# A hybrid convolution and sparse attention layer: a projection of norms moved, the norm spread by transposes, three buffers for probabilities, and other orders for four engines

**Profile.** How to read it: one execution, slowest core, us unless ns; L and a number is a source line. 1 busy time by engine, 2 the same in 40 slices (tenths; PEclk the granted TensorE clock), 3 DMA queues, 4 the chain that set the end, 5 groups by cost and what they waited for, 6 DMA issues and landing times.

```text
span 216.5 us, 2783 instructions; the slowest of 8 cores (212.7 to 216.5 us)
## 1 busy us (share of the span) xinstructions
PE 189.7 (88%) x948; PEld 156.8 (72%) x948; DVE 130.1 (60%) x319; ACT 124.8 (58%) x210; POOL 118.5 (55%) x66
## 2 busy tenths in 40 slices
PE   7889999479999999998069999998999999589970
PEld 7667888168888888885058888998788886468850
DVE  0437601679559759887997582580437572893534
ACT  3557768794444554463765363433369893874640
POOL 1034000030793999566099992029544898999550
PEclk9999999999999999999859988998889999979996
DMA  4999999938236859460640048763656567833002
GB/s 104 283 304 341 333 337 308 316 100 250 39 111 210 238 178 232 69 207 11 122 159 0 3 159 285 234 193 102 204 183 201 191 200 228 243 106 100 0 0 97
DMA packets 13726, 37.77 MB, mean 174 GB/s; under 512 B 2176, under 2 KB 4608, under 8 KB 13712
## 3 DMA queue, kind: packets, MB, share of 16 engines
q1 hardware_dynamic: 13568, 37.34, 56.4%
q10 hardware_dynamic: 144, 0.26, 0.3%
HBM read 34.38 MB, written 0.52 MB: 161 GB/s over the span
## 4 chain that ended last, share of the span: by engine, by line
PE 49%; DVE 12%; DMA 10%; ACT 9%; SPq 8%; issue 5%; POOL 3%; POOLq 1%; DVEq 1%; ACTq 0%
PE banks L539 11%; PE banks L541 11%; PE banks L540 11%; DMA wraw<-units 10%; PE banks L612 7%; ACT junk_high L889 4%; SPq L388 4%; POOL wlo L470 3%; PE banks L753 3%; PE banks L742 2%; SPq L370 2%; PE banks L766 2%; DVE ge L1124 2%; DVE cand L1126 2%; ACT whi L798 1%
## 5 line engine op out<-in xcount | busy, mean ns | idle before, releaser
L470 POOL TENSOR_TENSOR wlo<-wraw,whi 128x1024 fp32r<-128x1024 f32 x26 | 61.7, 2397 | 62.2 <-ACT whi L798 38.2
L798 ACT ACTIVATE whi<-wraw 128x1024 fp32r<-128x1024 f32 x24 | 24.8, 1051 | 12.7 <-DMA wraw<-units 12.6
L539 PE MATMUL banks<-whi,xh 128*128 128x512 f32 x72 | 29.6, 411 | 0.0
L541 PE MATMUL banks<-whi,xl 128*128 128x512 f32 x72 | 29.3, 406 | 0.0
L540 PE MATMUL banks<-wlo,xh 128*128 128x512 f32 x72 | 29.3, 406 | 0.0
L539 PE MATMUL banks<-xh,whi 128*128 128x512 f32 x64 | 25.2, 394 | 2.3 <-DVE Kf L1008 1.3
L540 PE MATMUL banks<-xl,whi 128*128 128x512 f32 x64 | 24.9, 390 | 0.0
L541 PE MATMUL banks<-xh,wlo 128*128 128x512 f32 x64 | 24.9, 389 | 0.0
L889 ACT ACTIVATE junk_low<-key,cand 128x512 bf16<-128x512 f32 x16 | 11.5, 721 | 11.2 <-DVE cand L1126 8.0
L889 ACT ACTIVATE junk_high<-key,cand 128x512 bf16<-128x512 int16 x16 | 11.5, 721 | 10.4 <-DVE cand L1126 10.4
L539 PEld LDWEIGHTS banks<-whi,xh 128*128 128x128 f32 x72 | 14.4, 201 | 2.9
(11 more groups left out here) (202 smaller groups left out, 440.2 us busy)
## 6 DMA issues: line engine op xcount, KB each, us to landing
wraw<-units SPq DMA_DIRECT2D x30, 512.0 KB, 4.4
rows<-x_rows SPq DMA_DIRECT2D x8, 512.0 KB, 17.8
xraw<-xT SPq DMA_DIRECT2D x7, 512.0 KB, 11.1
more_raw<-units SPq DMA_DIRECT2D x5, 512.0 KB, 4.5
whi_raw<-units SPq DMA_DIRECT2D x4, 512.0 KB, 5.1
iqraw<-w_iq SPq DMA_DIRECT2D x2, 520.0 KB, 20.3
adm<-admit SPq DMA_DIRECT2D x2, 512.0 KB, 4.7
xg<-own_T SPq DMA_DIRECT2D x1, 520.0 KB, 5.5
```

Of the source, the lines that this page charges most:

```text
L470: g.tensor_tensor(unit_lo(n), unit_raw(n), unit_hi(n).bitcast(F32), ALU.subtract).then_inc(S["w_lo"], 1)
L539: mm(acc, lh, rh, start=first, stop=False)
L541: return mm(acc, ll, rh, start=False, stop=last)
L798: A(unit_hi(n), unit_raw(n), ACT.Copy).then_inc(S["v_w_hi"] if n in V_UNITS else S["w_hi"], 1)
```

**Old kernel.**

| | us |
|---|---|
| median of 3 runs | 216.24 (216.18 to 216.42) |
| the profiled execution | 218.32 |
| span of its slowest core (core 6) | 216.5 |
| spans of the other cores | 212.7 to 216.4 |

**Task.**

```
xn = rms_norm(x, norm_pre_g)
proj = xn @ w_in
(h, b_gate, c_gate, z_conv, q, k, v, z_attn, q_idx, k_idx, w_idx) = split(proj)
y_conv = short_conv_mixer(h, b_gate, c_gate, conv_w) * silu(z_conv)
q, k, q_idx, k_idx = rope_partial(...)          # first quarter of each head
score = sum_h w_idx[h] * relu(q_idx[h] . k_idx) # admissible keys only
sel = top_k(score, 256)
o = softmax(q . k[sel] / 8) @ v[sel]            # 8 heads of 64
y = concat([y_conv, o * silu(z_attn)]) @ w_out
x = x + rms_norm(y, norm_post_g)
```

**Patch.**

- **Norm by transposes.** `diag` and its two products are gone. PE transposes each column of `rstd`, broadcast to 128 columns, eight times (four to a bank), and ACT copies `rbc` before it rounds unit 2, not after. On DVE the first two `scale_k` stand ahead of the indexer's sums, the other two behind them, and the small operands of the own rows' norm (`half_rstd`, `r2_diag`) behind the indexer's first product.
- **Squared norm.** Its product stands right behind the last step of K, without the wait for `QTl`; ACT's copy (`B`) moves from step 23 to step 10, and the transposes of the queries wait for that copy. `Q` moves from step 20 to step 17, `V3` and `V4` come one step earlier.
- **Free banks.** The first pair's scores go to banks 0 to 3 in place of 0, 1, 5 and 6 (`s_bank`), so that the first `S` waits for `hT` and no longer for `u`.
- **Three places.** `Pr` holds three heads; `m` of head `a` waits for the transposes of head `a - 3`, before `a - 2`.
- **Halves.** `yq` is computed in two halves of 256 columns; output quarters 0 and 1 wait for the first alone.
- **Order.** `convolve` stands behind unit 24, before behind unit 31. The lists of PE, ACT and DVE are written in another order.

```
-TASKS = {3: ["P"], 7: ["R4", "R5"], 8: ["R6", "R7"], 17: ["V0"], 18: ["V1"], 19: ["V2"], 20: ["Q"], 22: ["V3"],
+TASKS = {3: ["P"], 7: ["R4", "R5"], 8: ["R6", "R7"], 10: ["B"], 17: ["Q", "V0"], 18: ["V1"], 19: ["V2"], 21: ["V3"],
...
-            pe.wait_ge(S["diag_ready"], 1)
+            pe.wait_ge(S["rstd_ready"], 1)
             for n, b in enumerate((2, 7)):
-                mm(pb[b], ones[:], diag[...], start=True, stop=True).then_inc(S["rbc_psum"], 1)
+                for t in range(4):
+                    i = nc.tensor.transpose(pb[b][:, t * P:(t + 1) * P], rstd[:, 4 * n + t:4 * n + t + 1].to_broadcast((P, P)), ident[:])
+                i.then_inc(S["rbc_psum"], 1)
...
             k_second(KB - 1)
+            pe.wait_ge(S["q_ready"], 1)
+            pe.wait_ge(S["r2_built"], 2)
+            mm(pb[7][:, 0:OWN], ones[:], r2_diag[:], start=True, stop=True).then_inc(S["r2_psum"], 1)
...
                     pe.wait_ge(S["q_rope"], 6)
+                    pe.wait_ge(S["r2_ready"], 1)
...
-                if t == 4:
-                    pe.wait_ge(S["qT_lo"], 1)
-                    pe.wait_ge(S["r2_built"], 2)
-                    mm(pb[7][:, 0:OWN], ones[:], r2_diag[:], start=True, stop=True).then_inc(S["r2_psum"], 1)
...
                     if a == 0:
                         pe.wait_ge(S["qT_lo"], 1)
-                        pe.wait_ge(S["u_ready"], 1)
+                        pe.wait_ge(S["h_ready"], 1)
...
-                                i = mm(pb[5 * half + n], q[r:r + HD, a, :], k[r:r + HD, a, cols], start=first, stop=last)
+                                i = mm(pb[s_bank(2 * a + half) + n], q[r:r + HD, a, :], k[r:r + HD, a, cols], start=first, stop=last)
...
-            round_unit(2)
             for n, b in enumerate((2, 7)):
                 act.wait_ge(S["rbc_psum"], n + 1)
                 A(rbc[:, n * HALF:(n + 1) * HALF], pb[b], ACT.Copy).then_inc(S["rbc_ready"], 1)
+            round_unit(2)
...
-                    if a >= 2:
-                        dve.wait_ge(S["t_psum"], 2 * (a - 1))
+                    if a >= 3:
+                        dve.wait_ge(S["t_psum"], 2 * (a - 2))
```

More of the change, by code:

```diff
@@ L228, in build @@
         qs, _, _ = place("qs", [P, DC], F32, last_v)
-        Pr, o_Pr, e = place("Pr", [P, 2, SEQ], F32, X)
+        Pr, o_Pr, e = place("Pr", [P, 3, SEQ], F32, X)
         PT, o_PT, e = place("PT", [P, 2, TILES, 2, P], F32R, e)
@@ L280, in v_parts, with s_bank @@
             return VP[:, t, :, 0, :], VP[:, t, :, 1, :]
+        def s_bank(a):
+            return 2 if a == 1 else 5 * (a % 2)
         def v_psum(t):
@@ L736, in _ @@
                         pe.wait_ge(S["s_masked"], 2 * a)
+                    if a == 1:
+                        pe.wait_ge(S["u_ready"], 1)
                     for n in range(2):
@@ L926, in _ @@
                     act.wait_ge(S["s_masked"], a + 1)
-                    A(Pr[:, a % 2, :], Pr[:, a % 2, :], ACT.Exp, bias=nmax[:, a:a + 1], scale=-1.0, accum_out=rsum[:, a:a + 1]).then_inc(S["p_ready"], 1)
+                    A(Pr[:, a % 3, :], Pr[:, a % 3, :], ACT.Exp, bias=nmax[:, a:a + 1], scale=-1.0, accum_out=rsum[:, a:a + 1]).then_inc(S["p_ready"], 1)
                 if kind == "t":
@@ L1018, in rest_of_v @@
                 V.scalar_tensor_tensor(lo, v_psum(t), rstd[:, t:t + 1], hi.bitcast(F32), ALU.mult, ALU.subtract).then_inc(S["v_lo"], 1)
+            scale_k(0)
+            scale_k(1)
+            for n in range(2):
+                dve.wait_ge(S["ki_tmp"], n + 1)
+                cols = slice(n * HALF, (n + 1) * HALF)
+                V.tensor_tensor(kk[0:HD, cols], pb[n][0:HD, :], ks[0:HD, cols], ALU.add).then_inc(S["ki_sum"], 1)
+            scale_k(2)
+            scale_k(3)
             dve.wait_ge(S["ki_tables_loaded"], 32)
@@ L1022, in _ @@
             V.tensor_tensor(kc[0:ROT, :], kk[0:ROT, :], rotC[0:ROT, :], ALU.mult).then_inc(S["ki_rope"], 1)
-            for j in range(4):
-                scale_k(j)
+            halo = rstd[:, TILES - 2:TILES - 1]
+            dve.wait_ge(S["rstd_ready"], 1)
+            dve.wait_ge(S["ident_ready"], 2)
+            V.tensor_scalar(half_rstd[:], own, 0.5, None, ALU.mult)
+            V.scalar_tensor_tensor(half_rstd2[:], own, 0.5, own, ALU.mult, ALU.mult)
+            V.tensor_scalar(r2_diag[:, HALO:OWN], ident[:], own, own, ALU.mult, ALU.mult).then_inc(S["r2_built"], 1)
+            V.tensor_scalar(r2_diag[:, 0:HALO], ident[:, P - HALO:P], halo, halo, ALU.mult, ALU.mult).then_inc(S["r2_built"], 1)
             dve.wait_ge(S["rope_loaded"], 32)
@@ L1202, in _, with y_high, y_whole, y_low @@
                     dve.wait_ge(S["conv_step"], 5)
-                    flat_cv = cv[:].rearrange("p b s -> p (b s)")
-                    V.tensor_tensor(yTh[:, 0:CB, :].rearrange("p b s -> p (b s)"), pb[7], flat_cv, ALU.mult).then_inc(S["yc_hi"], 1)
-                    V.tensor_tensor(pb[7], pb[7], flat_cv, ALU.mult).then_inc(S["y_conv"], 1)
-                    dve.wait_ge(S["yc_hi"], 1)
-                    dve.wait_ge(S["y_conv"], 1)
-                    V.tensor_tensor(yTl[:, 0:CB, :].rearrange("p b s -> p (b s)"), pb[7], yTh[:, 0:CB, :].bitcast(F32).rearrange("p b s -> p (b s)"), ALU.subtract).then_inc(S["yc_lo"], 1)
+                    part = [slice(2 * h, 2 * h + 2) for h in range(2)]
+                    gate = [pb[7][:, 2 * h * P:(2 * h + 2) * P].rearrange("p (b s) -> p b s", s=P) for h in range(2)]
+                    def y_high(h):
+                        V.tensor_tensor(yTh[:, part[h], :], gate[h], cv[:, part[h], :], ALU.mult).then_inc(S["yc_hi"], 1)
+                    def y_whole(h):
+                        V.tensor_tensor(gate[h], gate[h], cv[:, part[h], :], ALU.mult).then_inc(S["y_conv"], 1)
+                    def y_low(h):
+                        dve.wait_ge(S["yc_hi"], h + 1)
+                        dve.wait_ge(S["y_conv"], h + 1)
+                        V.tensor_tensor(yTl[:, part[h], :], gate[h], yTh[:, part[h], :].bitcast(F32), ALU.subtract).then_inc(S["yc_lo"], 1)
+                    y_high(0)
+                    y_whole(0)
+                    y_high(1)
+                    y_low(0)
+                    y_whole(1)
+                    y_low(1)
             dve.wait_ge(S["gP_loaded"], 16)
```

41 lines of the change are left out of this document (13 added, 28 removed).

**Effect.** Change in run time: -3.7%.

The changed kernel takes 208.4 us where the kernel before takes 216.2: a ratio of 0.963, with a 95% interval of 0.957 to 0.969. On the first of the two chips of the later runs it was 209.21 beside 217.47, 0.963 again (0.959 to 0.968). The forecast was 205.9 with a range of 201.5 to 210.5. So the sign is right and the time lies within the range, but the gain is 8 us and not 10.3.

What follows compares the result with a forecast made beforehand. The prediction took PE as the bound, computing 189.7 of 216.5 us, with gains only where it waits. It summed -12.5 up to S0 and +2.2 after to -10.3, off the 216.24 median: 205.9 us, range 201.5 to 210.5.

Steps and rivals of the forecast that it cites:

- Stage 1: The norm: with `rbc` copied earlier, PE reaches the transposes of the indexer's rotated query about 1.8 us earlier.
- Stage 2: The squared norm's product: its 8.44 us wait goes, and V ends near 122, or near 125 at the lower clock.
- Stage 3: The search: waits for V4, V5 (0.84 + 2.12) and `over` (2.92) go, 0.2 is added; last candidate at 127.1.
- Stage 4: Convolution and S0: a new wait of about 2 us ahead of C; S0 at 139.3, 12.5 us earlier.
- Stage 5: From S0 to the end: four old waits (4.0) go, new ones taken as 6.2 come; net +2.2 us.
- the walk: Stepping through the four lists from S0 on, which gave 9.2 us of new waits if everything else keeps pace.
- Rival C: From T5 on and at W4.0, short waits bring the half clock: slower than before, 219 with all blocks; chance 0.03.
- Rival B: From C on the lower clock stays, all matmuls at 0.26 for 0.23: +4 us, 209.9; chance 0.17.
- Rival A: From S0 on the new waits hardly come, only 2 of 9.2 us left: 201.7; chance 0.20.

Runs made afterwards that it cites:

- e13: Kernel before with only the norm part changed: transposes, `rbc` copied ahead of unit 2, DVE's new order there; 214.63 us, ratio 0.990.
- e3: Changed kernel with the norm put back as before; 212.43 us, ratio 0.978.
- e9: Kernel before with only `QTl` and its copy moved from step 20 of the search to step 17; 211.12 us, ratio 0.972.
- e2: Changed kernel with the squared norm's product back behind tile 3 of V, its copy back in step 23, `QTl` left in step 17; 209.10 us, ratio 0.962.
- e4: Changed kernel with everything from S0 on as before: lists, two places in `Pr`, old banks, `yq` in one piece; 208.27 us, ratio 0.959.
- e1: Kernel before with only the squared norm's product moved behind K's last step, and its copy to step 10; 209.70 us, ratio 0.967.
- e0: Changed kernel run again without an edit, as the mark for the others; 209.21 us, ratio 0.963.
- e12: Changed kernel with attention's old lists, V6 and V7 inside the search, T4 ahead of W5.3, DVE and ACT entries reordered to match; 203.08 us, ratio 0.936.
- e7: Changed kernel with `t4` moved in ACT's list ahead of two scalings and the roundings of units 32 and 33; 209.42 us, ratio 0.964.

**Why the prediction was right, and where it was off.**

- **Stage 1, the norm: -1.8.** The rows came as worked out (41.02 for 41.0, 41.65 for 41.6, 45.95 for 45.6), the last of them 49.50: 1.3 earlier on this core, and on the mean core 1.8 (49.0 for 50.8). Alone the part is worth 2.2 us (e13), taken out again 3.1 (e3), by the mean spans 2.0 and 2.2. The eight transposes took 1.03 us, forecast 1.2.
- **Stage 2, the squared norm.** Right: no wait, V at 1.00, its end at 122.4 (forecast 122). But the prediction laid the 8.44 us at the product's place; e9 and e2 show that moving `QTl` to step 17 would have taken most of them as well. Of that move it priced only the 0.2 us that it adds.
- **Stage 3, the search.** The waits for V4 and V5 and for `over` are gone. The last candidate was there at 128.1 for 127.1: half of that is stage 1.
- **Stage 4.** The new wait ahead of C came, 2.99 for about 2, and S0 at 140.07 for 139.3: 11.8 earlier on this core, for 12.5.
- **Stage 5: +2.2.** Right in its sum and nearly in its parts: W4.0 1.50 for 1.9, W4.1 0.96 for 0.9 to 1.1, T5 2.46 for 2.7, O2 0.65 and O7 0.79 for 0.9 each; O4 and F0 did not wait. 6.4 for 6.2, and e4 confirms that the old lists are 2.3 shorter. In part this is luck: the walk gave 9.2, and the 6.2 was a choice between that and nothing. And the +2.2 came on the mean core (59.5 for 57.3 to the last matmul), not on the core that it was worked out on (59.7 for 58.7).
- **The step that failed is the last line of the sum,** "-12.5 + 2.2 = -10.3 ... 205.9 for the median". The difference was worked out on one core of one execution and taken off a median. From S0 to the last matmul that core took 58.7 us, and in 148 to 162 it ran at 0.81; core 7 alone was like it, and the mean core took 57.3. Nor was the execution like others: its mean span over the cores is 214.8 us and its mean granted clock 0.944, where 32 further executions of the same kernel have 212.9 to 214.5 and 0.947 to 0.958. That execution lay 2.1 above before's median, the changed kernel's profiled one 1.2 below its own. Between these two single executions the difference is 11.1; between the medians it is 7.8 and 8.3.
- **The half clock was priced at the wrong place.** Rival C had it for T5 and W4.0. T5 does have it, on six of eight cores, but before had a like stretch there too, so it cost nothing new. What was new is the wait ahead of C: with it C takes 9.0 for 7.3 on two cores of the changed kernel and on six in e1. That wait stood in the forecast as 2 us and nothing more. How much of the miss it makes is not shown (see the last section). Rival C's sums are off too: at 1.2 us each it decides from 9 blocks (10.3 us above the sum), not 11, and with all 24 it would be 235, not 219.
- **Rival B** did not come: PE is denser than before and ran on this core at 1.00 in both long stretches, 100.4 to 122.4 and C. The Trainium skill's rule (TensorE: Matmul & The Clock Gate, Part 1: The HAM clock gate) would have had 13/16 there; no core of this profiled execution shows that level.
- **Rival A** fell with the waits: 6.4 of the 9.2 came.

**What to carry to other kernels.**

A wait has two ends, the waiter's place and the time of what it waits for. Ask for both, since either move may take it, and here one word of a table brought three quarters of the gain of the whole change. Before a new order of lists is kept, it should be run against the old one with all other parts in place: its own waits are easily hidden under a gain made elsewhere. And where eight cores make one time, work out a difference from the marks of all of them, not from the slowest core, and from more than one execution.

**What was not expected.**

**A pause can cost more than its length.** Behind waits of 2.4 to 3.0 us, and behind three of 1.16, 1.40 and 0.77 close together, the granted clock fell to 0.50 on some cores and not on others. C on core 7 of e0, behind a wait of 2.69, beside H ahead of it:

```profile
122.84:130.10 7.26, 7.26 (x65) 7.12 (x63) 4.74 (x20) 4.82 (x12) 7.18 (x4) 1.00 0.95 288
132.80:141.80 9.00, 8.96 (x64) 8.88 (x64) 6.27 (x6) 2.07 (x3) 3.12 (x2) 0.81 0.23 75
```

C's 64 matmuls take 9.0 us, as many of the same shape in H 7.3. For S0 that is 1.7 on top of the wait, and it comes and goes from one core to the next. It need not reach the end: in the first profile of the changed kernel cores 3 and 5 lose the clock in C, but then W4.1 does not wait there and no such stretch follows T5's wait. They end at 205.2 and 204.7 us, the others at 204.1 to 205.4.

**DVE and POOL hold each other up.** In e12 core 0 has its `bias` 3 us late, and ends last. DVE's scan there takes 4.33 us and the comparison 2.95; on core 1 the same rows take 2.29 and 1.29. DVE on core 0, then on core 1:

```profile
130.39 4.33 DVE L1144 TENSOR_TENSOR_SCAN mC<-mE,zero 128x1024 f16<-128x1024 bf16 x1
...
135.00 2.95 DVE L1149 SCALAR_TENSOR_TENSOR mE<-mC,need,over 128x1024 bf16<-128x1024 f16 x1
```

```profile
130.84 2.29 DVE L1144 TENSOR_TENSOR_SCAN mC<-mE,zero 128x1024 f16<-128x1024 bf16 x1
...
133.42 1.29 DVE L1149 SCALAR_TENSOR_TENSOR mE<-mC,need,over 128x1024 bf16<-128x1024 f16 x1
```

and POOL on core 0 beside it:

```profile
129.89 2.69 POOL L496 TENSOR_TENSOR KL<-Kf,KH 128x1024 fp32r<-128x1024 f32 x1
132.53 4.34 POOL L473 TENSOR_TENSOR more_lo<-more_raw,more_hi 128x1024 fp32r<-128x1024 f32 x1
```

The scan ends at 134.7, which is about POOL's end at 132.6 and its own 2.29 behind that; POOL's next split ends at 136.9, which is about the scan's end and its own 2.37. Each waits for the other's whole instruction. The Trainium skill (SBUF — State Buffer, section SBUF: two separate sides) calls the port pair that the two share an exclusive lock, held for a whole instruction by whichever starts first; this trace agrees. On core 1 POOL was through with that split at 130.3, before the scan began. It is not e12 alone: the scan takes 4.33 or 4.34 us on core 4 of e0, cores 2 and 5 of e4 and cores 5 and 6 of e7 as well, and there, too, S0 waits (1.9 to 2.8 us). To order POOL's work so that this can't happen was not tried.
